# A causal depthwise convolution on TensorE: block-diagonal products read in place, and a new order of the first tile's v and u

**Profile.** One profiled execution on the slowest core, in us unless ns is written; L12 is line 12 of the kernel. 1 busy time (PEld: TensorE's weight loads), 2 busy tenths in 40 slices (PEclk: granted clock), 3 DMA queues, 4 the chain that ended last, 5 costly groups with the idle time before them and its releaser, 6 DMA issues.

```text
span 848.4 us, 12720 instructions; the slowest of 8 cores (840.2 to 848.4 us)
## 1 busy us (share of the span) xinstructions
PE 809.8 (95%) x4248; PEld 388.0 (46%) x4248; DVE 439.5 (52%) x676; ACT 300.5 (35%) x582; POOL 85.2 (10%) x102
## 2 busy tenths in 40 slices
PE   3887999999999999999999999999999999999996
PEld 2443564444466444434444444444444444444443
DVE  4577376788746766766533332333323323325447
ACT  3465366577963444442111111111111111134544
POOL 5031242562000000000100000000010000000000
PEclk9989899999999999999999999999999999999999
DMA  8998653009793799459780009400095000002114
GB/s 184 282 197 130 143 104 59 1 11 187 138 173 40 113 128 139 79 116 149 114 136 0 2 0 136 89 1 1 0 132 92 1 1 1 0 2 100 50 75 173
DMA packets 82431, 73.79 MB, mean 87 GB/s; under 512 B 56832, under 2 KB 65680, under 8 KB 82240
## 3 DMA queue, kind: packets, MB, share of 16 engines
q0 software_dynamic: 21360, 41.36, 29.9%
q1 hardware_dynamic: 61008, 31.62, 16.9%
HBM read 81.09 MB, written 8.39 MB: 105 GB/s over the span
## 4 chain that ended last, share of the span: by engine, by line
PE 87%; DMA 4%; issue 3%; DVE 3%; ACT 2%; POOL 0%; SPq 0%; DVEq 0%; ACTq 0%; POOLq 0%
PE psB L618 41%; PE psA L618 40%; DMA sb_h<-x 2%; DMA sb_hnT<-sb_hs1w 1%; PE psA L669 1%; PE psA L869 1%; PE psB L869 1%; DMA sb_win<-sb_aTT 1%; ACT sb_junk L991 1%; DVE sb_hs1w L1368 1%; PE psA L766 0%; PE psB L766 0%; PE psA L896 0%; PE psB L669 0%; PE psB L630 0%
## 5 line engine op out<-in xcount | busy, mean ns | idle before, releaser
L1580 DVE TENSOR_TENSOR sb_h<-psB,sb_h 128x512 f32<-128x512 f32 x111 | 75.6, 689 | 63.9 <-PE psB L618 63.9
L991 ACT ACTIVATE sb_junk<-sb_h 128x1024 bf16<-128x1024 f32 x63 | 66.5, 1055 | 74.1 <-DVE sb_h L1580 53.6
L1713 DVE TENSOR_TENSOR sb_hmid<-psA,sb_sg 128x512 bf16<-128x512 f32 x45 | 31.1, 691 | 114.8 <-PE psA L618 105.1
L1265 ACT ACTIVATE sb_sg<-psB 128x512 f32<-128x512 f32 x44 | 26.3, 597 | 175.2 <-PE psB L618 171.2
L1265 ACT ACTIVATE sb_sg<-psA 128x512 f32<-128x512 f32 x44 | 26.2, 597 | 169.5 <-PE psA L618 169.4
L618 PE MATMUL psB<-sb_wd,sb_hmid 128*128 128x512 bf16 x358 | 85.4, 379 | 0.0
L618 PE MATMUL psA<-sb_hnT,sb_wg 128*128 128x512 bf16 x352 | 83.1, 379 | 2.0 <-DMA sb_hnT<-sb_hs 2.0
L618 PE MATMUL psA<-sb_hnT,sb_wu 128*128 128x512 bf16 x360 | 85.0, 379 | 0.0
L618 PE MATMUL psA<-sb_wd,sb_hmid 128*128 128x512 bf16 x346 | 82.8, 379 | 1.4 <-DVE sb_hmid L1713 1.4
L1713 DVE TENSOR_TENSOR sb_hmid<-psB,sb_sg 128x512 bf16<-128x512 f32 x43 | 29.7, 691 | 104.4 <-PE psB L618 101.2
L618 PE MATMUL psB<-sb_hnT,sb_wg 128*128 128x512 bf16 x352 | 83.2, 379 | 0.0
(11 more groups left out here) (200 smaller groups left out, 965.9 us busy)
## 6 DMA issues: line engine op xcount, KB each, us to landing
out<-sb_yb SPq DMA_DIRECT2D x15, 512.0 KB, 2.7
sb_h<-x SPq DMA_DIRECT2D x8, 512.0 KB, 12.1
sb_h<-x POOLq DMA_DIRECT2D x8, 512.0 KB, 34.7
sb_wg<-ffn_w_gate_up POOLq DMA_DIRECT2D x2, 1536.0 KB, 15.5
sb_wu<-ffn_w_gate_up POOLq DMA_DIRECT2D x2, 1536.0 KB, 24.4
sb_wd<-ffn_w_down POOLq DMA_DIRECT2D x2, 1536.0 KB, 31.2
sb_w_glu<-w_in POOLq DMA_DIRECT2D x4, 512.0 KB, 20.9
sb_w_uv<-w_in POOLq DMA_DIRECT2D x2, 1024.0 KB, 16.3
```

What stands on the lines that cost most here:

```text
L991: i = act.activation(out=junk[:], in_=k.h[:, g, :], func=AF.Square, accum_out=k.stat_t[:, si, g:g + 1])
L1265: act.activation(out=k.sgb[m % 2][:], in_=b.f32(), func=AF.Silu).then_inc(b.out, 1)
L1580: i = dve.tensor_tensor(out=k.h[:, g, hf * 512:(hf + 1) * 512], in0=b.f32(), in1=k.h[:, g, hf * 512:(hf + 1) * 512], op=ALU.add)
L1713: dve.tensor_tensor(out=k.hmid[i % 2][:, c, :], in0=b.f32(), in1=k.sgb[m % 2][:], op=ALU.mult).then_inc(b.out, 1)
```

**Old kernel.**

| | before |
|---|---|
| device time, median of 3 runs | 851.41 us (848.01 to 853.43) |
| profiled execution, span of the slowest core | 848.4 us |
| PE busy | 809.8 us (95%) |
| DVE busy | 439.5 us (52%) |
| ACT busy | 300.5 us (35%) |
| POOL busy | 85.2 us (10%) |
| spans of the cores 0 to 7 | 842.0, 848.2, 846.1, 841.7, 845.4, 840.2, 842.7, 848.4 us |

**Task.**

```python
hn = rmsnorm(h, norm_mix_g)
za, zg, zu, zv = split(hn @ w_in + b_in)          # 512 columns each
a = za * sigmoid(zg)                              # GLU
a = causal_depthwise_conv(a, conv_w, conv_b)      # width 31, one filter per channel
conv_out = silu(layernorm(a, conv_ln_g, conv_ln_b))
u = gelu(zu); v = layernorm(gelu(zv), gm_ln_g, gm_ln_b)
gm_out = u * (lower_triangular(w_s) @ v + b_s)    # per head, in chunks of 128 positions
h = h + concat([conv_out, gm_out]) @ w_out
h = h + cross_attention(rmsnorm(h, norm_xa_g), mn, ...)
h = h + swiglu(rmsnorm(h, norm_ffn_g), ...)
return rmsnorm(h, final_norm_g)
```

**Patch.** Each weight matrix becomes 128x128: four channels on the diagonal, a 32x32 block for each. The two blocks of positions are two matmuls that accumulate in PSUM, and the moving operand is read straight from `aTT`, whose channel and block axes change places so that 64 blocks lie side by side. `win` and its DMAs are gone. The spread matrices are twice as large: per chunk there are four spread operations of 2,048 elements a partition in place of two. The order also changes: chunk 0 comes ahead of the last chunk of the GLU, chunk 1 behind it, then v(0), u(0), chunks 2 and 3, v(1).

```diff
-    k.tbd_t = [tile("tbd%d" % i, at, [128, 32, 2, 64], BF16) for i, at in enumerate((R4, R4 + 8 * KB, R6))]
+    k.tbd_t = [tile("tbd%d" % i, at, [128, 32, 2, 128], BF16) for i, at in enumerate((R4 + 16 * KB, R4, R2))]
     k.tbd_t.append(k.tbd_t[0])
-    k.win = [tile("win%d" % i, at, [128, 2, 2, 64, 32], BF16) for i, at in enumerate((R4 + 16 * KB, R2))]
-    k.aTT = tile("aTT", R5, [128, 4, 65, 32], BF16)
+    k.aTT = tile("aTT", R5, [128, 4, 32, 65], BF16)
-    k.ytmp = [tile("ytmp%d" % i, R6 + 10 * KB + 2 * KB * i, [128, 512], F32) for i in range(2)]
+    k.ytmp = [tile("ytmp%d" % i, (R6 + 6 * KB if i < 2 else R4 - 4 * KB) + 2 * KB * i, [128, 512], F32) for i in range(4)]
...
-    windows(sp, k, 0, "first")
...
-    windows(sp, k, 0, "third")
-    windows(sp, k, 0, "last")
...
-    windows(pool, k, 1, "first")
     pool.wait_ge(k.tbda.sem, k.tbda.count(0, 1))
+    pool.wait_ge(k.tbd.sem, k.tbd.count(0, 3))
     pool.dma_start(out=k.tc[:, 0], in_=k.tz_d[:, 2]).then_inc(k.ld_tz[1], 16)
-    windows(pool, k, 1, "third")
-    pool.wait_ge(k.tbd.sem, k.tbd.count(1, 1))
-    pool.dma_start(out=k.tc[:, 1], in_=k.tz_d[:, 3]).then_inc(k.ld_tz[2], 16)
...
-    windows(pool, k, 1, "last")
+    pool.wait_ge(k.tbda.sem, k.tbda.count(1, 1))
+    pool.wait_ge(k.tbd.sem, k.tbd.count(1, 3))
+    pool.dma_start(out=k.tc[:, 1], in_=k.tz_d[:, 3]).then_inc(k.ld_tz[2], 16)
...
+    def conv(ch):
+        four = k.r1.take4("C", ch)
+        for b, n in four:
+            if n:
+                pe.wait_ge(b.out, n)
+        pe.wait_ge(k.tbda.sem, k.tbda.count(ch, 1 if ch < 2 else 0))
+        pe.wait_ge(k.tbd.sem, k.tbd.count(ch, 3))
+        pe.wait_ge(k.aT.sem, k.aT.count(NT1 - 1, ch))
+        for r in range(32):
+            b, n = four[r // 8]
+            for own in range(2):
+                i = pe.matmul(b.half[:, r * 64:(r + 1) * 64], lhsT=k.tbd_t[ch][:, r, own, :],
+                              rhs=k.aTT[:, ch, r, own:own + 64], start=(own == 0), stop=(own == 1))
+            if r % 8 == 7:
+                i.then_inc(b.full, 1)
...
+            if t == 3 and c == 3:
+                pe.wait_ge(k.aT.sem, k.aT.count("halo"))
+                conv(0)
             glu_gate(t, c)
...
-        for r in range(32):
-            b, n = four[r // 8]
-            for g in range(2):
-                i = pe.matmul(b.half[64 * g:64 * g + 64, r * 64:(r + 1) * 64], lhsT=k.tbd_t[ch][:, r, g, :],
-                              rhs=k.win[ch // 2][:, ch % 2, g, :, r], start=True, stop=True)
...
-    for ch in (2, 3):
+    def conv_made(ch):
         for j in range(4):
             made(k.r1, "C", ch, j)
...
+    conv_made(0)
+    conv(1)
+    pe.wait_ge(k.ld_win["uv0"], 16)
+    pe.wait_ge(k.ld_win["uv1"], 16)
+    v(0)
+    conv_made(1)
     u(0)
+    conv(2)
+    conv(3)
+    conv_made(2)
     v(1)
+    conv_made(3)
     mix(0)
     u(1)
...
# ScalarE
+    spread(2, 0)
+    conv_rows(1)
     gelu_v(0)
     rstd_v(0)
+    act.wait_ge(k.ld_tz[2], 16)
+    spread(3, 0)
     gelu_u(0)
+    conv_rows(2)
+    conv_rows(3)
     gelu_v(1)
...
# VectorE
-        i = dve.transpose(out=k.aTT[:, c, 1 + 16 * t:17 + 16 * t, :],
+        i = dve.transpose(out=k.aTT[:, c, :, 1 + 16 * t:17 + 16 * t].rearrange("p r b -> p b r"),
...
+    expand(2, 1)
+    conv_rows(1)
     dve.wait_ge(k.ld_bv, 16)
     v_rows(0)
+    dve.wait_ge(k.ld_tz[2], 16)
+    expand(3, 1)
     v_normal(0)
+    conv_rows(2)
+    conv_rows(3)
     v_rows(1)
```

More of the change, by code:

```diff
@@ L146, in declare @@
     k.bv_d = din("bv", [512])
-    k.vec_d = din("vec", [128, 40])
+    k.vec_d = din("vec", [128, 48])
     k.tz_d = din("tz", [128, 4, 32, 2, 32])
@@ L164, in declare @@
     k.ld_tz = [load("tz%d" % i) for i in range(3)]
-    k.ld_win01 = [load("windows_of_three_tiles_%d" % g) for g in range(2)]
-    k.ld_win2 = [[load("windows%d_%d" % (i, g)) for g in range(2)] for i in range(4)]
     k.ld_wout = load("wout")
@@ L189, in declare @@
     k.idb, k.one = flag("identity"), flag("a_one")
-    k.tbda = flag("third_toeplitz_spread")
+    k.tbda = flag("toeplitz_spread_by_act")
     k.stat, k.lnr, k.rstd = flag("sum_of_squares"), flag("log_mean_square"), flag("rstd_ready")
@@ L221, in declare @@
     k.ones_b = tile("ones_b", p + 256, [128, 128], BF16)
-    k.vec = tile("vec", p + 512, [128, 40], F32)
+    k.vec = tile("vec", p + 512, [128, 48], F32)
+    p += 32
     k.stat_t = tile("stat", p + 672, [128, 4, NSUB], F32)
@@ L327, in declare @@
     return k
[L330 to L365, removed]
 def sync_program(sp, k):
@@ L536, in pool_program @@
     pool.dma_start(out=k.w_uv[:, 4:8, :], in_=w_in_v[:, 4:8, 1024:2048]).then_inc(k.ld_win["uv1"], 16)
-    windows(pool, k, 1, "last")
-    for j in range(4):
-        b, n = k.r1.find("C", 3, j)
-        pool.wait_ge(b.full, n + 1)
+    pool.wait_ge(k.tbda.sem, k.tbda.count(1, 1))
+    pool.wait_ge(k.tbd.sem, k.tbd.count(1, 3))
+    pool.dma_start(out=k.tc[:, 1], in_=k.tz_d[:, 3]).then_inc(k.ld_tz[2], 16)
+    pool.wait_ge(k.y.sem, k.y.count(3, NT1 - 1))
     pool.dma_start(out=k.w_out[:], in_=k.w_out_d.rearrange("(k p) n -> p k n", p=128)).then_inc(k.ld_wout, 16)
@@ L747, in pe_program @@
                                   lhsT=k.ones_b[:, 0:64], rhs=k.wsT_t[:, hd, :], start=True, stop=True)
[L748 to L759, removed]
-        for g in range(2):
-            pe.wait_ge(k.ld_win01[g], 80)
-            pe.wait_ge(k.ld_win2[ch][g], 32)
-        for r in range(32):
-            b, n = four[r // 8]
-            for g in range(2):
-                i = pe.matmul(b.half[64 * g:64 * g + 64, r * 64:(r + 1) * 64], lhsT=k.tbd_t[ch][:, r, g, :],
-                              rhs=k.win[ch // 2][:, ch % 2, g, :, r], start=True, stop=True)
-            if r % 8 == 7:
                 i.then_inc(b.full, 1)
@@ L814, in project @@
                                    k.w_out[:, q, hf * 512:(hf + 1) * 512]) for q in range(8)])
-    for ch in (2, 3):
+    def conv_made(ch):
         for j in range(4):
             made(k.r1, "C", ch, j)
[L820 to L823, removed]
-    u(0)
+    conv_made(0)
[4 more added lines that the diff above has]
+    conv_made(1)
+    u(0)
+    conv(2)
+    conv(3)
+    conv_made(2)
     v(1)
+    conv_made(3)
     mix(0)
@@ L1029, in spread @@
             act.wait_ge(k.tbda.sem, k.tbda.n)
-        i = act.activation(out=k.tbd_t[ch][:, :, :, 32 * m:32 * m + 32], in_=k.tc[:, 0, :, :, :],
+        i = act.activation(out=k.tbd_t[ch][:, :, :, 32 * m:32 * m + 32], in_=k.tc[:, ch % 2, :, :, :],
                            func=AF.Identity, scale=k.vec[:, 37 + m:38 + m])
@@ L1068, in act_program, with conv_rows @@
     finish(0, 12, 16)
+    def conv_rows(ch):
+        for t in range(NT1):
+            out(k.r1, "C", ch, t)
+            i = act.activation(out=k.yT[:, ch, 32 + 512 * t:32 + 512 * (t + 1)], in_=k.ytmp[ch // 2 * 2 + t % 2][:],
+                               func=AF.Identity, bias=bias(16 + ch))
+            i.then_inc(k.y.sem, k.y.hit(ch, t))
     for t in range(2, NT1):
         for c in range(4):
+            if t == 3 and c == 3:
+                conv_rows(0)
             sigmoid(t, c)
@@ L1088, in act_program @@
                 if c == 0:
[L1089 to L1101, removed]
+                    act.wait_ge(k.hsx.sem, k.hsx.count("gained"))
+                spread(1, c)
     def gelu_v(t):
@@ L1108, in gelu_v @@
                 full(k.r1, "mix", t - 2, s)
-            elif t == 0 and s == 0:
-                act.wait_ge(k.tbd.sem, k.tbd.count(3, 3))
+            elif s == 0:
+                act.wait_ge(k.tbd.sem, k.tbd.count(2 + t, 3))
+                act.wait_ge(k.tbda.sem, k.tbda.count(2 + t, 0))
             i = act.activation(out=k.gv_t[:, 4 * (t % 2) + s, :], in_=k.gz[s % 2][:], func=AF.Gelu_apprx_tanh)
@@ L1120, in gelu_u @@
             elif c == 0:
-                act.wait_ge(k.y.sem, k.y.count(3, 3))
+                act.wait_ge(k.aT.sem, k.aT.count(NT1 - 1, 3))
             i = act.activation(out=k.u_t[:, c, :], in_=b.f32(), func=AF.Gelu_apprx_tanh, bias=bias(8 + c))
@@ L1167, in squares_mix @@
             squares(1, 4 * t + s, k.junk1)
+    b, n = k.r1.find("glu", NT1 - 1, "a", 3)
+    act.wait_ge(b.full, n + 1)
+    act.wait_ge(k.ld_tz[1], 16)
+    spread(2, 0)
+    conv_rows(1)
     gelu_v(0)
     rstd_v(0)
+    act.wait_ge(k.ld_tz[2], 16)
+    spread(3, 0)
     gelu_u(0)
+    conv_rows(2)
+    conv_rows(3)
     gelu_v(1)
@@ L1415, in halo_glu, with expand @@
         dve.wait_ge(k.axh.sem, k.axh.count("masked"))
-        i = dve.transpose(out=k.aTT[:, :, 0, :], in_=k.ah_t[:])
+        i = dve.transpose(out=k.aTT[:, :, :, 0], in_=k.ah_t[:])
         i.then_inc(k.aT.sem, k.aT.hit("halo"))
-    def expand(ch):
-        for m in range(2):
-            if m > 0:
+    def expand(ch, lo):
+        for m in range(lo, 4):
+            if m > lo:
                 dve.wait_ge(k.tbd.sem, k.tbd.count(ch, m - 1))
@@ L1426, in expand, with conv_rows @@
             i.then_inc(k.tbd.sem, k.tbd.hit(ch, m))
+    def conv_rows(ch):
```

(35 more changed lines are left out.)

**Estimate beforehand.** TensorE was taken to bound the kernel (95% busy). Terms of -7.5 (convolution), -6 (copies), +5 (wait at chunk 3) and +1.5 us (clock) gave -7 us: 844.5 us, range 836 to 852 us.

**After the run.** New time over old: 1.0172, so slower.

The changed kernel took 864.01 us (863.03 to 864.85, 4 runs), the kernel before, timed beside it, 849.71 us: a ratio of 1.0172, with a 95% interval of 1.0138 to 1.0206. It is slower by 14.3 us. All cores are slower: their spans are 857.2 to 862.2 us, where they had been 840.2 to 848.4 us.

The account below looks back on a forecast made before the run.

Parts of the forecast that it names:

- The sum: Whole kernel: three terms and a lower clock, -7.5 - 6 + 5 + 1.5 = -7 us.
- The products: Convolution on TensorE: a chunk's 64 matmuls take 1.9 us in place of 3.78; four chunks save about 7.5 us.
- The copies: Last tile's transposes: without copies, less DMA traffic beside them; some 7 us on slow cores alone, counted as 6 us.
- The wait at chunk 3: Chunk 3 needs u(0)'s banks, so TensorE waits for ScalarE's 14.6 us chain and stands about 5 us.
- the clock: TensorE's clock falls again after standing at chunk 3, for another 1.5 us.
- The other side: Late transposes, six added VectorE spreads in the gelu chain, 10 us wait at chunk 3: 854 us; slower by over 1%: 0.07.

**Why the prediction was wrong.**

The prediction was 844.5 us, 0.8% faster, with a chance of 0.07 for slower by over 1%; the kernel took 864.0 us, 1.7% slower (ratio 1.0172, 1.0138 to 1.0206). The main cause is VectorE's transposes of the GLU. They write the same 512 elements as before, but each 130 bytes from the last, and take 2.47 us in place of 0.71, sixteen times; VectorE's busy time is 24 us longer for it (467.9 us, and 443.5 with only this write put back). That makes VectorE the bound of the GLU stage, and TensorE waits there for copies and sums that stand behind the transposes on VectorE (4.6, 4.4, 3.3 and 2.1 us on the slowest core, with a low clock after some of the waits). With nothing changed but the addresses of that write, side by side as before, the kernel went from 864.0 to 851.4 us, 0.9982 of the time before (0.9968 to 0.9995). That kernel feeds the products mixed-up data, so it shows the cost and is no way out.

Point by point:

- **The sum left out the transposes.** This is the step that failed. The sum had three terms (the shorter products of the convolution, the copies into `win` that fall away, and a new wait ahead of the convolution's last chunk, chunk 3). It put the change of VectorE's transposes, whose output the diff rearranges, at nothing and gave no reason. The term that was missing is 12.4 us on core 5 up to the first product of the convolution, and that alone turns the sum of -7 us round. The Trainium skill, in Advanced Engine Details and Errata, section Memory Cachelines, says that SBUF is accessed in lines of 16 bytes, at full rate only where subsequent accesses fall into the same line. The traces agree in kind: at 128 and at 130 bytes the transpose took 2.47 us, and 0.71 us with the elements side by side.
- **The products: right.** Forecast were 1.9 us a chunk in place of 3.78; at full clock a chunk took 2.11 us, which saves 6.7 us in four chunks where 7.5 were forecast. Two that came behind waits on the slowest core took 2.98 and 3.57 us. On core 5, with the transposes' write put back side by side, v(0) (the first tile's v) started 10.9 us earlier than before the change, two chunks being moved behind it.
- **The copies: right in mechanism, too large at the end.** Forecast were 6 us on the slow cores. Without the copies the last transposing DMA landed in 3.2 us at most on the slowest core, where one took 11.5 us and held core 7 up for 4.6 us. The cores came closer together: v(2), the third tile's v, starts within 2.8 us on the eight cores (156.9 to 159.7), where it started within 8.2 us before (140.0 to 148.3). Behind that they drift apart again, to spans 5.0 us apart (8.2 before), so that the slowest core is left with about 3 us of the 6. In the kernel with the transposes' write put back, v(2) starts between 141.4 and 143.4 us, and the spans lie 7.0 us apart (842.3 to 849.3). Why the cores drift apart there was not found.
- **The wait at chunk 3: right, and somewhat larger.** Chunk 3 waits until ScalarE has taken the first tile's u out of the banks that it needs. Forecast were 5 us and 1.5 us for the clock; it was 7.0 us, 6.1 with the transposes' write put back. ScalarE's chain took 14.6 us (121.98 to 136.57), as forecast, but TensorE had only 8.1 us of work left in it where 9.4 were counted. Chunk 3 then took 1.5 us longer at the low clock, and the 16 matmuls behind it 4.80 us in place of 3.62. So the wait gives back what the products gain, as forecast, but another order does not help. With all four chunks ahead of v(0) once more, and the transposes' write side by side, the kernel took 851.7 us, and TensorE waited 3.3 and 2.7 us for the rows of earlier chunks; with the second tile's v put ahead of chunks 2 and 3, it took 858.2 us. Which work of VectorE and ScalarE holds TensorE there was not taken apart: the six added spreads of VectorE and the two of ScalarE were not taken out one by one.
- **What is left besides the transposes.** Core 5 had no transposing DMA to wait for, so the forecast's terms for it, without the copies, are -7.5 + 5 + 1.5 = -1 us; it took 17.0 us more. The transposes' stage is 12.4 of the 18 us between. Most of the rest are the longer wait (2 us), the smaller gain of the products (0.8 us) and 2.2 us between v(1) and v(2), where TensorE waits 1.5 us more for VectorE. So the sum would have been too low without the transposes as well: with their write put back the kernel took 851.4 us, 7 us above the forecast.
- **The other side was seen, for other reasons.** The prediction's way to a slower kernel, 854 us, was late DMAs, the added spreads in the gelus' chain and a wait of 10 us at chunk 3. The DMAs were early, and the wait was 7.0 us; the slowdown came from a write that this account did not have.

Reading the turned axes on TensorE's side is no way out either: with the old packed transposes and matmuls that read columns 64 bytes apart, a chunk took 7.24 us in place of 2.11, and the kernel 867.6 us.

**What to carry to other kernels.**

In this kernel the turned axes of a bf16 tile in SBUF were paid for by the engine that touched the tile with a distance: by VectorE's write (2.47 us in place of 0.71 a transpose) or by TensorE's read (7.24 us in place of 2.11 a chunk). So when a diff turns the axes of a tile so that a matmul can read side by side, price the write that fills the tile as a change of its own, even though its shape, type and count stay. An engine at half load is not free for it: on core 5, from 38 us to the work behind the third GLU chunk of the last tile, VectorE was busy for 40.0 of 52.4 us before the change, and the longer transposes made it the bound (62.6 of 64.8 us). And where TensorE waits for rows of other engines, moving its work about can move the wait and not the time; compare the time from one fixed point to the next, not the wait.

**What the runs showed of the hardware.**

- A 32x32 block transpose of VectorE, 128x512 elements of bf16 from SBUF to SBUF, took 0.71 us with the output side by side, and 2.47 us with its elements 128 or 130 bytes apart. Not every distance cost: the transposes of the convolution's rows (128x512, f32), which read PSUM with 256 bytes between elements and write side by side, took 0.70 us.
- Matmuls of 64 columns and 128x128 weights took 33 ns each with the columns side by side (2.11 us for 64) and 113 ns with columns 64 bytes apart (7.24 us for 64). The spaced ones took as long at a mean granted clock of 0.50 (7.25 us from 133.53 us on) as at 0.90 (7.24 us from 126.47 us on), and the clock fell to 0.50 while they ran, without any wait of TensorE just before. Windows of the kernel with the spaced read (busy us of PE, PEld, DVE, ACT and POOL with counts, then the granted clock, DMA share and GB/s):

```profile
core 0: us, PE busy (x) PEld busy (x) DVE busy (x) ACT busy (x) POOL busy (x), PEclk, DMA share, GB/s
90.00:95.00 5.00, 5.00 (x42) 4.24 (x41) 2.23 (x5) 0.47 (x1) 0.04 (x1) 0.96 0.72 124
95.00:100.00 5.00, 5.00 (x37) 3.88 (x36) 1.31 (x2) 0.60 (x1) 0.00 (x0) 0.50 0.01 3
```

TensorE counts as busy throughout, but between 95 and 100 us the granted clock is 0.50, and the 16 dense matmuls that follow at 98.31 us took 5.13 us in place of 3.62. So the spaced read cost the work behind it as well.
